# Moving the first chunk's gate matmuls into the sixth attention iteration

### What is the reference?

```python
# x: (8, 2048, 1024) float32, one layer
proj = x @ w_in[layer]                  # q | k | v (3 groups x 8 heads x 64) | SSM input 512 | gate logits 2 x 1024
...
gate_logits = proj[..., 3 * QKV_WIDTH + SSM_WIDTH:].reshape(bsz, s, N_BRANCH, D_MODEL)
# branch A: rotary q/k, dilated window attention (window 128/512/2048, dilation 1/4/16), merged by denominators
y_attn = attn.reshape(bsz, s, ATTN_WIDTH).astype(x.dtype) @ w_attn_br[layer]
# branch B: 32 groups of a complex diagonal state space, gelu, GLU
y_s = glu[..., :SSM_WIDTH] * jax.nn.sigmoid(glu[..., SSM_WIDTH:])
y_ssm = y_s @ w_ssm_br[layer]
gates = jax.nn.sigmoid((gate_logits + b_gate[layer]).astype(jnp.float32))
mixed = gates[..., 0, :] * y_attn.astype(jnp.float32) + gates[..., 1, :] * y_ssm.astype(jnp.float32)
mix_out = mixed.astype(x.dtype) @ w_out[layer]
h = layer_norm(DN_ALPHA * x + mix_out.astype(x.dtype), ln1_g[layer], ln1_b[layer])
ff = (jax.nn.silu(h @ w_ff_gate[layer]) * (h @ w_ff_up[layer])) @ w_ff_down[layer]
x = layer_norm(DN_ALPHA * h + ff.astype(h.dtype), ln2_g[layer], ln2_b[layer])
```

### Which lines change?

The gate sums of the first chunk (tc 0) are made in iteration 5. `gate_unit` is called 16 times, once per block, behind that block's `values`, and each time makes 8 matmuls of 512 columns into PSUM bank 7; `gate_out` copies the sum to SBUF on ScalarE, and SyncE's queue stores it to HBM (`glog`) and loads it again for mixing's sigmoids. Gate weights are copied to bf16 in HBM on GpSimd's queue in iteration 4 in place of the down weights, whose two copies go into mixing (n 5 and n 18). Three loads of SSM kernels move from SyncE's queue to GpSimd's, between masks of iteration 5; w_out and the first LayerNorm's rows are loaded later in mixing. The order of the gate weights in HBM changes so that one half of a tile is contiguous. The number of matmuls is the same.

```diff
-    WG = [at("WG%d" % i, A0 + o, [128, NKT, 2, 128], BF16)
-          for i, o in enumerate((20480, 36352, 37376, 9216, 10240, 11264))]
+
+    WG, GL = ([at("%s%d" % (nm, i), A0 + o, shape, dt) for i, o in enumerate((20480, 36352, 37376, 9216, 10240, 11264))]
+              for nm, shape, dt in (("WG", [128, 2, NKT, 128], BF16), ("GL", [128, 2, 512], F32)))
+    GH = [at("GH%d" % i, A0 + o, [128, NKT, 128], BF16) for i, o in enumerate((7168, 7680, 3584))]
+    GS = [at("GS%d" % i, A0 + 18432 + 512 * i, [128, 512], F32) for i in range(2)]
...
+        if (hq, m) == (1, 6):
+            e.wait_ge(p_gate, 16)
...
+                if it == 5:
+                    gate_unit(e, bi)
...
+    def gate_unit(e, u):
+        e.wait_ge(d_gh[u % 3], 16 * (u // 3 + 1))
+        if u:
+            e.wait_ge(a_gst, u)
+        else:
+            e.wait_ge(a_vev, 48)
+        for kt in range(NKT):
+            ins = e.matmul(PS[7], lhsT=GH[u % 3][:, kt, :], rhs=xT[:, kt, 0:512], start=(kt == 0), stop=(kt == NKT - 1))
+        ins.then_inc(p_gate, 1)
...
-                if n < 8:
-                    e.wait_ge(d_wgf[n % NWG], 16 * (n // NWG + 1))
-                else:
-                    e.wait_ge(d_wg[n % NWG], 16 * (n // NWG - (1 if n % NWG < 2 else 0)))
-                for br in range(2):
+                if tc:
+                    e.wait_ge(d_wg[n % NWG], 16 * ((n - 8) // NWG + 1))
+                for br in range(2 if tc else 0):
                     if tc >= 3 and dt == 0:
                         e.wait_ge(v_ht, 4 * (tc - 2))
-                    if 2 * n + br >= 2:
+                    if n == 8:
+                        e.wait_ge(v_acc, 96)
+                    else:
                         e.wait_ge(a_gate, 2 * n + br - 1)
                     for kt in range(NKT):
-                        ins = e.matmul(PS[4 + br], lhsT=WG[n % NWG][:, kt, br, :], rhs=xT[:, kt, csl],
+                        ins = e.matmul(PS[4 + br], lhsT=WG[n % NWG][:, br, kt, :], rhs=xT[:, kt, csl],
                                        start=(kt == 0), stop=(kt == NKT - 1))
                     ins.then_inc(p_gate, 1)
...
+                if it == 5 and bi:
+                    gate_out(e, bi - 1)
...
+        gate_out(e, 15)
...
+    def gate_out(e, u):
+        e.wait_ge(p_gate, u + 1)
+        if u == 0:
+            e.wait_ge(g_q, 48)
+        if u >= 2:
+            e.wait_ge(d_gst[u % 2], 16 * (u // 2))
+        e.activation(out=GS[u % 2][:], in_=PS[7], func=AF.Copy).then_inc(a_gst, 1)
...
+            if q == 0 and bank == 0:
+                for i in range(2):
+                    e.wait_ge(d_gst[i], 128)
...
-                    e.wait_ge(p_gate, 2 * n + br + 1)
+                    if tc:
+                        e.wait_ge(p_gate, 2 * n + br + 1)
+                    else:
+                        e.wait_ge(d_gl[n % NWG], 16 * (n // NWG + 1))
                     if n >= 2:
                         e.wait_ge(v_ms, n - 1)
-                    e.activation(out=GT[br][n % 2][:], in_=PS[4 + br], func=AF.Sigmoid,
+                    e.activation(out=GT[br][n % 2][:], in_=PS[4 + br] if tc else GL[n % NWG][:, br, :], func=AF.Sigmoid,
                                  bias=bgate[:, br * 8 + dt:br * 8 + dt + 1]).then_inc(a_gate, 1)
...
-                e.dma_start(out=fdb[:, 0:11, :], in_=w_fd_d[:, 0:11, :]).then_inc(d_cd, 16)
-                e.dma_start(out=fdb[:, 11:22, :], in_=w_fd_d[:, 11:22, :]).then_inc(d_cd, 16)
+                for n in range(0, 8, 2):
+                    e.dma_start(out=gtb[n:n + 2], in_=w_gate_d[n:n + 2]).then_inc(d_cg, 16)
...
+                if it == 5 and bi in (4, 8, 13):
+                    load_kernels(e, (4, 8, 13).index(bi))
...
+    def load_kernels(e, q):
+        if q == 0:
+            e.wait_ge(p_qk, 80)
+        elif q == 1:
+            e.wait_ge(p_pv, 80)
+        elif q == 2:
+            e.wait_ge(v_gen, V["hp", 5])
+        e.dma_start(out=SCB[q % 3][:], in_=mscr[q, :, 2:5, :]).then_inc(d_mb[q], 16)
...
-        def load_wg(n):
-
-            if n == 0:
-                e.wait_ge(p_y, 12)
-            if n == 1:
-                e.wait_ge(p_y, 16)
-            if n == 3:
-                e.wait_ge(v_norm, 32)
-            if n >= NWG:
-                e.wait_ge(p_gate, 2 * (n - NWG) + 2)
-                e.wait_ge(d_gs[n % NWG], 16)
-            e.dma_start(out=WG[n % NWG][:], in_=w_gate_d[n]).then_inc(d_wgf[n % NWG], 16)
-
-        for n in range(6):
-            load_wg(n)
...
-                if n < 2:
-                    load_wg(6 + n)
                 if n == 2:
                     load_x_rows(e, 0)
                     load_x_rows(e, 1)
+                if n == 5:
+                    e.dma_start(out=fdb[:, 0:11, :], in_=w_fd_d[:, 0:11, :]).then_inc(d_cd, 16)
+                if n == 18:
+                    e.dma_start(out=fdb[:, 11:22, :], in_=w_fd_d[:, 11:22, :]).then_inc(d_cd, 16)
...
+        def load_gh(u):
+            if u >= 3:
+                e.wait_ge(p_gate, u - 2)
+            e.dma_start(out=GH[u % 3][:], in_=gtb[u // 2, :, u % 2, :, :]).then_inc(d_gh[u % 3], 16)
+
         e.wait_ge(p_v, 48)
         load_inputs(0)
+        e.wait_ge(d_cg, 64)
+        for u in range(3):
+            load_gh(u)
         load_input_map(1)
         load_inputs(1)
 
-        e.wait_ge(p_qk, 80)
-        load_inputs(2)
-        load_kernels(0)
-        e.wait_ge(p_pv, 80)
-        load_inputs(3)
-        load_kernels(1)
-        for q in range(2, 4):
-            e.wait_ge(v_gen, V["hp", 2 * q - 3])
-            load_phases(q)
-            load_input_map(q)
-        e.wait_ge(v_gen, V["hp", 5])
-        load_kernels(2)
+        def store_gate_sum(u):
+            e.wait_ge(a_gst, u + 1)
+            e.dma_start(out=glog[u // 2, :, u % 2, :], in_=GS[u % 2][:]).then_inc(d_gst[u % 2], 16)
+
+        for u in range(16):
+            store_gate_sum(u)
+            if u < 13:
+                load_gh(u + 3)
+            if u in (3, 7):
+                q = 2 + u // 7
+                e.wait_ge(v_gen, V["hp", 2 * q - 3])
+                load_phases(q)
+                load_input_map(q)
+            if u == 2:
+                e.wait_ge(p_qk, 80)
+                load_inputs(2)
+            if u == 5:
+                e.wait_ge(p_pv, 80)
+                load_inputs(3)
...
-        def store_wg(n):
-            e.wait_ge(d_wgf[n % NWG], 16 * (n // NWG + 1))
-            e.dma_start(out=gtb[n], in_=WG[n % NWG][:]).then_inc(d_gs[n % NWG], 16)
+
+        def load_gate_sums(n):
+            if n >= NWG:
+                e.wait_ge(a_gate, 2 * (n - NWG) + 2)
+            e.dma_start(out=GL[n % NWG][:], in_=glog[n]).then_inc(d_gl[n % NWG], 16)
...
         def load_wg(n):
-            e.wait_ge(p_gate, 2 * (n - NWG) + 2)
-            if n < 16:
-                e.wait_ge(d_gs[(n - 8) % NWG], 16 * ((n - 8) // NWG + 1))
-                if n < 14:
-                    e.wait_ge(d_gs[n % NWG], 16 * ((n - NWG) // NWG + 1))
+            if n < NWG + 8:
+                e.wait_ge(a_gate, 2 * (n - NWG) + 2)
+            else:
+                e.wait_ge(p_gate, 2 * (n - NWG) + 2)
             e.dma_start(out=WG[n % NWG][:], in_=gtb[n % 8]).then_inc(d_wg[n % NWG], 16)
...
-        for n in range(6):
-            store_wg(n)
-            if n == 2:
-                e.wait_ge(v_norm, 32)
-                e.dma_start(out=Wo[:], in_=brb[:, 12:20, :]).then_inc(d_wo, 16)
-
+        for i in range(2):
+            e.wait_ge(d_gst[i], 128)
+        e.wait_ge(p_y, 12)
+        load_gate_sums(0)
         e.wait_ge(p_y, 16)
-        e.dma_start(out=LN1[:], in_=lnt_v[:, 0:2, :]).then_inc(d_ln1, 16)
-        store_wg(6)
-        store_wg(7)
+        load_gate_sums(1)
+        load_gate_sums(2)
+        e.wait_ge(v_norm, 32)
+        for n in range(3, 8):
+            load_gate_sums(n)
         for n in range(8, 32):
             load_wg(n)
+            if n == 9:
+                e.dma_start(out=Wo[:], in_=brb[:, 12:20, :]).then_inc(d_wo, 16)
+            if n == 11:
+                e.dma_start(out=LN1[:], in_=lnt_v[:, 0:2, :]).then_inc(d_ln1, 16)
```

More of the change, by code:

```diff
@@ L58, in build_program @@
     w_u_d = din("w_u", [128, NKT, 512])
-    w_gate_d = din("w_gate", [8, 128, NKT, 2, 128])
+    w_gate_d = din("w_gate", [8, 128, 2, NKT, 128])
     ident_d = din("ident", [128, 128])
@@ L79, in build_program @@
     escr = nc.dram_tensor("escr", [4, 128, 3, 512], F32, kind="Internal").ap()
-    gtb = nc.dram_tensor("gtb", [8, 128, NKT, 2, 128], BF16, kind="Internal").ap()
+    gtb = nc.dram_tensor("gtb", [8, 128, 2, NKT, 128], BF16, kind="Internal").ap()
+    glog = nc.dram_tensor("glog", [8, 128, 2, 512], F32, kind="Internal").ap()
     ffb = nc.dram_tensor("ffb", [11, 128, NKT, 2, 256], BF16, kind="Internal").ap()
@@ L221, in build_program @@
     d_kx = sem("d_kx")
-    d_w1, d_ul, d_mb, d_eq = sems("d_w1", 2), sems("d_ul", 4), sems("d_mb", 3), sems("d_eq", 2)
+    d_w1, d_ul, d_mb, d_eq = sems("d_w1", 2), sems("d_ul", 4), sems("d_mb", 4), sems("d_eq", 2)
```

(13 more changed lines are left out.)

### What did one profiled run look like?

One profiled execution on the slowest core, in us unless ns is written; L12 is line 12 of the kernel. 1 busy time (PEld: TensorE's weight loads), 2 busy tenths in 40 slices (PEclk: granted clock), 3 DMA queues, 4 the chain that ended last, 5 costly groups with the idle time before them and its releaser, 6 DMA issues.

```text
span 1262.8 us, 20699 instructions; the slowest of 8 cores (1254.3 to 1262.8 us)
## 1 busy us (share of the span) xinstructions
PE 1161.1 (92%) x7496; PEld 601.2 (48%) x7496; DVE 695.0 (55%) x980; ACT 389.1 (31%) x516; POOL 318.5 (25%) x337
## 2 busy tenths in 40 slices
PE   4799889898999954799999999999999999999997
PEld 3564364555575543444444444444444444444443
DVE  5797957687867579732254645472521352153125
ACT  4562343344432243532215153332021111101110
POOL 4203644355554332122215253330000000000000
PEclk9899999998999955899999999999999999999999
DMA  9936989996768962797225328675264136216102
GB/s 160 174 120 153 123 162 122 130 158 79 99 87 118 133 226 70 210 220 243 101 100 201 132 95 300 222 247 188 84 250 151 49 137 228 103 67 233 35 17 84
DMA packets 49442, 183.48 MB, mean 145 GB/s; under 512 B 5728, under 2 KB 20832, under 8 KB 39904
## 3 DMA queue, kind: packets, MB, share of 16 engines
q0 software_dynamic: 12544, 58.23, 28.7%
q1 hardware_dynamic: 36224, 120.78, 28.3%
q10 hardware_dynamic: 576, 3.15, 0.7%
HBM read 192.68 MB, written 57.66 MB: 198 GB/s over the span
## 4 chain that ended last, share of the span: by engine, by line
PE 80%; DVE 8%; issue 5%; DMA 3%; ACT 3%; POOL 0%; DVEq 0%; ACTq 0%; POOLq 0%; SPq 0%
PE ps L1121 24%; PE ps L1142 12%; PE ps L823 9%; PE ps L1046 9%; PE ps L874 7%; PE ps L1088 4%; PE ps L841 3%; PE ps L929 2%; PE ps L1056 2%; PE ps L1061 2%; DVE BM L415 2%; PE ps L860 2%; PE ps L1031 2%; DMA xin<-x 1%; DMA WB<-w_qkv 1%
## 5 line engine op out<-in xcount | busy, mean ns | idle before, releaser
L1121 PE MATMUL ps<-xT,WF 128*128 128x512 bf16 x1408 | 304.7, 379 | 0.0
L1121 PEld LDWEIGHTS ps<-xT,WF 128*128 128x128 bf16 x1408 | 137.7, 98 | 165.6
L823 PE MATMUL ps<-xT,WB 128*128 128x512 bf16 x768 | 180.7, 382 | 10.3 <-DVE RC L350 5.0
L744 DVE TENSOR_TENSOR AT<-ps,SG 128x512 bf16<-128x512 f32 x88 | 60.9, 692 | 209.1 <-PE ps L1121 204.2
L1142 PE MATMUL ps<-Wdn,AT 128*128 128x512 bf16 x704 | 152.6, 379 | 0.0
L1446 POOL TENSOR_SCALAR_AFFINE_SELECT PB<-PB 128x512 bf16<-128x512 bf16 x150 | 102.2, 701 | 122.1 <-ACT PB L1186 122.1
L1186 ACT ACTIVATE PB<-ps 128x1024 bf16<-128x1024 f32 (+1 forms) x96 | 80.2, 835 | 136.6 <-PE ps L841 135.3
L1346 ACT ACTIVATE SG<-ps 128x512 f32<-128x512 f32 x88 | 52.6, 598 | 225.5 <-PE ps L1121 221.9
L1046 PE MATMUL ps<-xT,WG 128*128 128x512 bf16 x512 | 115.7, 379 | 0.0
L823 PEld LDWEIGHTS ps<-xT,WB 128*128 128x128 bf16 x768 | 70.8, 98 | 91.5 <-issue 19.8
L1142 PEld LDWEIGHTS ps<-Wdn,AT 128*128 128x128 bf16 x704 | 68.8, 98 | 83.1 <-issue 0.2
(11 more groups left out here) (158 smaller groups left out, 1353.6 us busy)
## 6 DMA issues: line engine op xcount, KB each, us to landing
WF<-ffb SPq DMA_DIRECT2D x44, 1024.0 KB, 8.1
WG<-gtb SPq DMA_DIRECT2D x24, 512.0 KB, 3.5
ffb<-w_ff POOLq DMA_DIRECT2D x11, 1024.0 KB, 43.5
hscr<-HT POOLq DMA_DIRECT2D x16, 512.0 KB, 5.1
XJ<-hscr SPq DMA_DIRECT2D x16, 512.0 KB, 4.2
WB<-w_qkv POOLq DMA_DIRECT2D x5, 1536.0 KB, 14.8
out<-PRE SPq DMA_DIRECT2D x15, 512.0 KB, 2.7
XJ<-x POOLq DMA_DIRECT2D x14, 512.0 KB, 3.5
```

The costliest lines, as they stand in the source:

```text
L744: e.tensor_tensor(out=AT[:, f, :], in0=PS[1 + 2 * (f % 2)], in1=SG[:], op=ALU.mult).then_inc(v_at, 1)
L823: ins = e.matmul(PS[bank], lhsT=WB[it % 2][:, kt, off:off + 128], rhs=xT[:, kt, tc * 512:(tc + 1) * 512], start=(kt == 0), stop=(kt == NKT ...
L1121: ins = e.matmul(PS[2 * (f % 2) + which], lhsT=WF[kk % NWS][:, kt, which, (f % 2) * 128:(f % 2) * 128 + 128], rhs=xT[:, kt, qt * 512:(qt + ...
```

### What were the times without the change?

| | |
|---|---|
| measured time | 1266.87 us (1265.21 to 1267.38) |
| profiled execution: its own time / span | 1264.71 us / 1262.8 us |
| spans of the 8 cores | 1254.3 to 1262.8 us |
| PE busy | 1161.1 us (92%) |
| DVE busy | 695.0 us (55%) |
| ACT busy | 389.1 us (31%) |
| POOL busy | 318.5 us (25%) |
| PE's share of the chain that ended last | 80% |

### What was predicted before the run?

TensorE was taken to pace mixing and VectorE iteration 5. The terms 28.9 - 5 - 3 + 1 give 22 us less, then 1 us towards later for DMA: 1246 us, with 1236 to 1261 us at 8 in 10.

### Did it help?

New time over old: 1.0097, so slower.

The changed kernel takes 1278.68 us (median; 1276.8 to 1280.76) against 1267.12 us for the kernel before, a ratio of 1.0097 (95% interval 1.0074 to 1.0119): slower by 11.6 us. 1246 us were predicted, with a range of 1236 to 1261 us. The profiled execution of the changed kernel took 1278.61 us; its slowest core, core 4, has a span of 1277.1 us.

A forecast was written before the change was run, and what follows sets the result against it.

The forecast's parts named there:

- 28.9 us of gate matmuls leave mixing: Mixing, first chunk: a quarter of the gate matmuls, 115.7 / 4 = 28.9 us at full clock, all on the path, goes.
- 5 us are lost again: Mixing, first chunk: gates no longer cover the wait for the GLU's results; 5 us charged, an estimate, leaving 24 us.
- The down weights' copies and the sums' loads compete in mixing for DMA: Mixing: little DMA competition expected from these copies and loads; the forecast leans 1 us later for it.
- charged 3 us in iteration 5: Iteration 5: 3 us, an estimate, for late values, late first weight load and waiting for the last store before first GELU.
- 1 us as gained behind it: Output matmuls behind iteration 5's first GELU: about 1 us gained from a raised clock.
- TensorE's granted clock rises for most of iteration 5: Iteration 5: clock expected above 0.50, as TensorE would be nearly always busy there; 60 us then fit under VectorE.
- The feared case: Iteration 5: clock stays 0.50, TensorE needs 89 us, not 65; about 1272 us; slower by over 0.2% given 0.06.

### Why was the prediction wrong?

The prediction said 1246 us, 20.9 us faster; 1278.68 us was measured, 11.6 us slower. The main cause is the two DMA copies that cast the down weights to bf16, which the change put into mixing on GpSimd's queue. With both left out and all else as changed, the kernel took 1246.37 us, a ratio of 0.9835 to the kernel before. That this is the forecast number is in part luck: the move gave 2.7 us more than forecast in mixing, and in that run attention's sixth iteration (iteration 5) and the outputs behind it cost 7.2 us (101.1 us against 93.9) where 2 were forecast. Below, chunks are the four parts of mixing, counted from 0, and a gate unit is the 8 gate matmuls added to one block of iteration 5; waits and single transfers are those of one core, stretches are medians of the eight.

1. The prediction: 28.9 us of gate matmuls leave mixing, and 5 us are lost again because they no longer cover the GLU's results. Right, and a little too careful: from chunk 0's first GLU matmul to chunk 1's the time fell from 51.3 to 24.6 us, 26.7 us against the 24 that the two numbers leave.

2. The prediction: "The down weights' copies and the sums' loads compete in mixing for DMA; I expect little of it." This step failed. The copies were priced at 1 us, without a reason, and cost 29.4 us by the stretches (32.3 by the kernel's time): chunk 1 up to the w_out matmuls took 63.7 us and not 48.9, and the stretch from the w_out matmuls of chunk 1's rows to chunk 3's GLU 30.7 us and not 16.1. With the second copy alone left out, only the second stretch recovered, to 16.1 us. The prediction left out the length of the packets on the two queues, and the transfers that would stand behind the copies.

3. How the first copy does it: while it runs, GpSimd's and SyncE's queues sent 47 and 44 packets in 10 us, but of 22.6 and 3.9 KB, so the gate weights got 0.17 MB of 1.23, and TensorE waited 12.7 us for them in all. With the bf16 down weights laid out in HBM so that a row is 2 KB, the packets were 340 and 335, the weights' queue moved 1.22 MB, chunk 1 took 49.0 us again, and the kernel 1264.93 us. The Trainium skill, "DMA: Bandwidth & Descriptors", section "Queues, rings and completion order", states that each DMA engine takes turns between the queues that have work, packet by packet. The traces agree: 47 against 44 packets in the changed kernel, 340 against 335 with short rows, and 129 against 130 with the copies moved back to the fifth iteration.

4. How the second copy does it: it was issued at 674.3 us on GpSimd's queue, 8 us ahead of a store of LayerNorm rows on the same queue. The store, usually 5.1 us, took 31.6 us and landed 2.6 us after the copy; VectorE waited 16.1 us for the buffer and TensorE 14.3 us for VectorE. Short rows did not help (32.3 us). Moving the stores to SyncE's queue as well did not either (33.9 us), since VectorE then waited for x rows behind the same copy. In these three kernels, on all eight cores, the first transfer issued behind the copy on GpSimd's queue landed 0.7 to 3.7 us after it. Whether that order alone makes the stall stays open: the moved stores, on the other queue, took 23.1 us and not 5.1, and the x rows were not moved. The Trainium skill, "DMA: Bandwidth & Descriptors", section "Issuing engines are not separate DMA queues", says that transfers of all issuing engines run on the same 16 DMA engines and interleave; the moved stores' 23.1 us beside the copy and the weight loads agrees.

5. The prediction charged 3 us in iteration 5 for late values, a late first weight load and a late last store, and took 1 us as gained behind it. Mis-sized: from the last value projection to mixing the time grew by 8.2 us, not 2. Of it 3.8 us are the start: the first gate weights were asked for only after the last value projection, TensorE waited 4.9 us for them (2.7 to 6.0 us over the cores), and the state matmuls that VectorE needs stood behind the first gate unit. With those loads issued earlier the start cost nothing more (4.2 us against 5.2 before) and the kernel took 1272.25 us. Another 2.7 us lie in the iteration itself, up to attention's last add. With one matmul in place of eight in each unit it shrank by 1.0 us, hardly more than runs differ in it (71.1 to 72.0 us), so what these 2.7 us are stays open. The last 1.8 us lie behind the last add, where 1 us was to be gained: TensorE waits there 1.9 us for GELU results and not 0.9 (medians). With one matmul per unit they are gone (19.4 us, 19.5 before the change).

6. The prediction: TensorE's granted clock rises for most of iteration 5. Right: from 455 to 510 us it was granted at 0.84 to 0.91 on the eight cores where it had been 0.50 to 0.59, and at 0.53 to 0.63 with one matmul per unit. The feared case, a clock that stays at 0.50 and a TensorE that sets the pace, did not come; VectorE stayed busy, for 9.3 to 9.4 of 10 us on the slowest core. The kernel got slower by another way than the one named.

Putting the copies back into the fifth attention iteration, behind the gate weights' copies, is no cure: the kernel took 1284.58 us, since a 256 KB load of gate weights then took 44.6 us beside them and iteration 5 began some 40 us late (its first state matmul at 48.6 us after the last value projection, not 9.0).

### What carries over to other kernels?

A large DMA that nobody waits for is not free: before it is moved, list what is issued on its own queue in the time that it runs, and compare its packets (MB divided by packets) with those of the queues beside it. Where it has long contiguous rows and a small, urgent load runs beside it, lay its destination out in shorter rows; here one changed line gave back all of the first stall, 14.7 us. Short rows did nothing for what stood behind the copy on its own queue. And when matmuls are moved into an engine's idle time, load their first operand ahead of the point where they start, and keep them from standing in front of what the busiest engine needs first.

### What was not expected of the hardware?

- While two DMA queues were busy, their shares followed packets, not bytes: one queue got 8.7% of the engines' time with 3.9 KB packets against 22.6 KB, and 48.4% with 3.6 KB (1.22 MB / 335) against 2.1 KB.
- The casting copies from HBM to HBM held the engines long: 1.06 MB written in 10 us at a share of 93.0%. With rows of 2 KB instead of 22 KB the same copy of 2.8 MB took 53.8 us and not 39.9, with more of the other queue's data in that time.
- A 256 KB load took 44.6 us beside such copies, where the median of the same loads in that run was 5.3 us.
